# Ada tiles folded on VectorE, one round of column groups on TensorE, and the bands loaded in Down

### What is the reference?

```python
m = (jax.nn.silu(c) @ w_ada + b_ada).reshape(c.shape[0], 1, N_MOD, D_MODEL)
mc = (jax.nn.silu(c_ctx) @ w_ada + b_ada).reshape(1, 1, N_MOD, D_MODEL)

def swiglu(u, wi, wo):
    g, up = jnp.split(u @ wi, 2, axis=-1)
    return (jax.nn.silu(g) * up) @ wo

h = post(h, swiglu(pre(h, m, 0, 0), ffn_wi[0], ffn_wo[0]), m, 0, 1, 0.5)
...
o = latent_mix(u @ w_in, kv_c, cos, sin, qk_g, rpb, conv_w, rows)
h = post(h, o @ w_o, m, 3, 3, 1.0)
h = post(h, swiglu(pre(h, m, 6, 4), ffn_wi[1], ffn_wo[1]), m, 6, 5, 0.5)
```

### What was edited?

VectorE multiplies the first six of a tile's eight row blocks by each vector's values and adds them up, into two sums of 128 x 384 (`fold`: 12 instructions per tile). TensorE adds up the partitions of the two sums (with a column of ones, `one_at`) and multiplies the last two row blocks as before: four products, one round of column groups. The tile is loaded in two halves by GpSimd's queue; ScalarE neither loads it nor waits for its row products. VectorE's granules in these stages are unrolled. The bands of the first layer are loaded when the Up products are done, and most constants after them instead of in the setup.

```diff
-                    sp.dma_start(const[:, 0:P], a["const"][:, 0:P]).then_inc(first_loaded.sem, 16)
+                    sp.dma_start(const[:, 0:2 * P], a["const"][:, 0:2 * P]).then_inc(first_loaded.sem, 16)
...
-                            pe.wait_ge(const_loaded.sem, const_loaded.at(16))
...
-                    dve.wait_ge(gain_loaded.sem, gain_loaded.at(16 * 8))
-                    dve.tensor_scalar(head_gain[:, 0::2], head_gain[:, 0::2], HD ** -0.5, None, ALU.mult)
...
-                    act.dma_start(const[:, P:CONST_W], a["const"][:, P:CONST_W]).then_inc(const_loaded.sem, 16)
...
-            def load(self, act, layer, tile):
-                v = a["w_ada"][layer].rearrange("(k p) c -> p k c", p=P)
-                act.dma_start(ada_slot, v[:, :, ds(tile * ADA_COLS, ADA_COLS)]).then_inc(ada_loaded.sem, 16)
...
+            FOLDED, FIRST_PART = 6, 4
+
+            def gpsimd(self, pool):
+                first, rest = slice(0, self.FIRST_PART), slice(self.FIRST_PART, KD)
+                for g, (layer, tile) in enumerate(self.tiles):
+                    v = a["w_ada"][layer].rearrange("(k p) c -> p k c", p=P)[:, :, tile * ADA_COLS:(tile + 1) * ADA_COLS]
+                    if g > 0:
+                        pool.wait_ge(ada_folded.sem, ada_folded.at(2 * (self.FOLDED * (g - 1) + self.FIRST_PART)))
+                    pool.dma_start(ada_slot[:, first, :], v[:, first, :]).then_inc(ada_loaded.sem, 16)
+                    if g > 0:
+                        pool.wait_ge(ada_multiplied.sem, ada_multiplied.at(g))
+                    pool.dma_start(ada_slot[:, rest, :], v[:, rest, :]).then_inc(ada_rest_loaded.sem, 16)
...
+            def mark(self, dve):
+                dve.memset(one_at, 0.0).then_inc(ada_marked.sem, 1)
+                dve.wait_ge(ada_marked.sem, ada_marked.at(1))
+                dve.memset(one_at[:, 31:32], 1.0).then_inc(ada_marked.sem, 1)
...
+            def fold(self, dve, g):
...
-                act.wait_ge(ada_multiplied.sem, ada_multiplied.at(g + 1))
-                if not isinstance(g, int):
-                    layer, tile = self.tiles[0]
-                    self.load(act, layer, tile + 1 + g)
-                elif g + 1 < self.n:
-                    self.load(act, *self.tiles[g + 1])
+                if g > 0:
+                    dve.wait_ge(ada_multiplied.sem, ada_multiplied.at(g))
+                steps = 2 * self.FOLDED
+                for kk in range(self.FOLDED):
+                    if kk == 0:
+                        dve.wait_ge(ada_loaded.sem, ada_loaded.at(16 * (g + 1)))
+                    if kk == self.FIRST_PART:
+                        dve.wait_ge(ada_rest_loaded.sem, ada_rest_loaded.at(16 * (g + 1)))
+                    for s in range(2):
+                        c = act_c[:, kk, 30 + s:31 + s]
+                        if kk == 0:
+                            ins = dve.tensor_scalar(ada_folds[s], ada_slot[:, 0, :], c, None, ALU.mult)
+                        else:
+                            dve.wait_ge(ada_folded.sem, ada_folded.at(steps * g + 2 * kk + s - 1))
+                            ins = dve.scalar_tensor_tensor(out=ada_folds[s], in0=ada_slot[:, kk, :], scalar=c, in1=ada_folds[s],
+                                                           op0=ALU.mult, op1=ALU.add)
+                        ins.then_inc(ada_folded.sem, 1)
...
             def rows(self, pe, g):
                 if self.has(g):
-                    pe.wait_ge(ada_loaded.sem, ada_loaded.at(16 * (g + 1)))
-                    ada_rows(pe, self.ROW_BANKS[g // ADA_ROWS], ada_slot, g % ADA_ROWS, g % ADA_ROWS == 0,
-                             g in (ADA_ROWS - 1, self.n - 1)).then_inc(ada_multiplied.sem, 1)
+                    pe.wait_ge(ada_rest_loaded.sem, ada_rest_loaded.at(16 * (g + 1)))
+                    pe.wait_ge(ada_marked.sem, ada_marked.at(2))
+                    pe.wait_ge(ada_folded.sem, ada_folded.at(2 * self.FOLDED * (g + 1)))
+                    bank, r = self.ROW_BANKS[g // ADA_ROWS], g % ADA_ROWS
+                    terms = [(one_at[:, 31 - s - 2 * r:63 - s - 2 * r], ada_folds[s]) for s in range(2)]
+                    terms += [(act_c[:, kk, 30 - 2 * r:62 - 2 * r], ada_slot[:, kk, :]) for kk in range(self.FOLDED, KD)]
+                    for q, (rows_of, weights) in enumerate(terms):
+                        last = pe.matmul(ps[32 * q:32 * q + 32, bank, 0:ADA_COLS], rows_of, weights,
+                                         start=(r == 0), stop=(g in (ADA_ROWS - 1, self.n - 1)))
+                    last.then_inc(ada_multiplied.sem, 1)
...
+                act.wait_ge(ada_multiplied.sem, ada_multiplied.at(self.n))
...
+        FOLDS = Arena(ADA.start - 2 * ADA_COLS - 64)
+        one_at = FOLDS.take(64)
+        ada_folds = [FOLDS.take(ADA_COLS) for _ in range(2)]
...
+                beside(dve)
...
-                        if ada is not None:
-                            ada.scalar(act, g)
-                            if isinstance(g, int) and g == KF - 1:
-                                ada.copy(act)
+                        if ada is not None and not more and g == KF - 1:
+                            ada.copy(act)
...
-                    if ada is not None:
-                        ada.load(act, *ada.tiles[0])
                     norm.scalar(act, lambda g: high_of(0, g))
-                    with_lead(act, KF, 2, granule, most=Ada.LOOPED if ada is not None else KF)
+                    with_lead(act, KF, 2, granule)
...
+                        if ada is not None:
+                            ada.fold(dve, g + 1)
                     norm.vector(dve, lambda g: low_of(0, g))
-                    with_lead(dve, KF, 2, granule)
+                    if ada is not None:
+                        ada.mark(dve)
+                        ada.fold(dve, 0)
+                    with_lead(dve, KF, 2, granule, most=0 if ada is not None else None)
                     if ada is not None:
                         ada.sums(dve)
                         ada.vector(dve)
-                    down.vector(dve)
...
                 @block.gpsimd
                 def _(pool):
+                    if ada is not None:
+                        ada.gpsimd(pool)
                     if bands_of is not None:
+                        pool.wait_ge(prod.sem, prod.at(KF))
                         load_bands(pool, bands_of)
+                    if late:
+                        load_late(pool)
+                        pool.wait_ge(rest_loaded.sem, rest_loaded.at(16 * LATE_LOADS))
...
+        def query_gains(dve):
+            dve.wait_ge(rest_loaded.sem, rest_loaded.at(16 * LATE_LOADS))
+            dve.tensor_scalar(head_gain[:, 0::2], head_gain[:, 0::2], HD ** -0.5, None, ALU.mult)
+
+        def load_late(pool):
+            pool.dma_start(const[:, 2 * P:CONST_W], a["const"][:, 2 * P:CONST_W]).then_inc(rest_loaded.sem, 16)
```

More of the change, by code:

```diff
@@ L300, in two_blocks @@
         gelu_done = signal("gelu_done")
+        ada_rest_loaded, ada_folded, ada_marked = (signal(n) for n in ("ada_rest_loaded", "ada_rows_folded", "ada_row_marked"))
         ada_loaded, ada_multiplied, ada_copied, ada_turned, ada_summed, ada_taken = (signal(n) for n in (
             "ada_tile_loaded", "ada_tile_multiplied", "ada_rows_copied", "ada_columns_made", "ada_columns_summed", "ada_columns_taken"))
-        first_loaded, late_loaded, tokens_loaded, const_loaded, gain_loaded, x_squared, x_added, x_summed = (signal(n) for n in (
-            "first_vectors_loaded", "late_vectors_loaded", "tokens_loaded", "const_loaded", "gains_loaded", "x_squared", "x_squares_added", "x_summed"))
+        first_loaded, late_loaded, tokens_loaded, rest_loaded, x_squared, x_added, x_summed = (signal(n) for n in (
+            "first_vectors_loaded", "late_vectors_loaded", "tokens_loaded", "rest_loaded", "x_squared", "x_squares_added", "x_summed"))
         low_turned, low_copied, low_weight_loaded, gates_made, gates_biased, gates_softened, decays_summed, decays_made, keys_ended, ends_turned = (
@@ L713, in two_blocks @@
         class Ada:
-            LOOPED = 16
             ROW_BANKS, COLUMN_BANKS = (4, 5), (6, 7)
@@ L723, in __init__ @@
                 self.of_bank = [min(ADA_ROWS, self.n), self.n - ADA_ROWS]
-            def load(self, act, layer, tile):
-                v = a["w_ada"][layer].rearrange("(k p) c -> p k c", p=P)
-                act.dma_start(ada_slot, v[:, :, ds(tile * ADA_COLS, ADA_COLS)]).then_inc(ada_loaded.sem, 16)
-            def has(self, g):
-                return not isinstance(g, int) or g < self.n
-            def scalar(self, act, g):
+            FOLDED, FIRST_PART = 6, 4
[9 more added lines that the diff above has]
+                    pool.dma_start(ada_slot[:, rest, :], v[:, rest, :]).then_inc(ada_rest_loaded.sem, 16)
@@ L743, in rows, with has @@
+            def has(self, g):
+                return g < self.n
             def rows(self, pe, g):
                 if self.has(g):
```

(35 more changed lines are left out.)

### Where does the old version spend its time?

How to read it: one execution, slowest core, us unless ns; L and a number is a source line. 1 busy time by engine, 2 the same in 40 slices (tenths; PEclk the granted TensorE clock), 3 DMA queues, 4 the chain that set the end, 5 groups by cost and what they waited for, 6 DMA issues and landing times. The chain is left out here.

```text
span 2825.6 us, 39184 instructions
## 1 busy us (share of the span) xinstructions
PE 2664.2 (94%) x16436; PEld 2270.7 (80%) x16436; DVE 1303.4 (46%) x1660; ACT 1181.2 (42%) x1631; POOL 42.9 (2%) x81
## 2 busy tenths in 40 slices
PE   4999999999899999899999999989987899898999
PEld 2677786877577787688886889989976899898998
DVE  3222235545422233422236464457556576555674
ACT  3222225444422223423226454444556465453664
POOL 2000000000000000200000000000000000000000
PEclk8999999999999999999999999999998999898999
DMA  8666422211466623332222324544510354341453
GB/s 282 211 223 205 157 93 90 60 60 60 149 203 209 204 93 103 85 117 89 89 75 90 90 90 154 182 162 148 179 60 31 124 184 172 133 150 60 149 178 120
DMA packets 277545, 375.49 MB, mean 133 GB/s; under 512 B 11132, under 2 KB 232824, under 8 KB 277280
## 3 DMA queue, kind: packets, MB, share of 16 engines
q1 hardware_dynamic: 228592, 300.50, 31.8%
q10 hardware_dynamic: 46576, 69.26, 7.4%
q0 software_dynamic: 2240, 3.75, 0.8%
HBM read 372.34 MB, written 1.16 MB: 132 GB/s over the span
## 5 line engine op out<-in xcount | busy, mean ns | idle before, releaser
L491 PE MATMUL ps<-uh,wh 128*128 128x256 f32 (+1 forms) x4128 | 1386.1, 336 | 58.6 <-DVE ul L859 38.3
L492 PE MATMUL ps<-ul,wh 128*128 128x256 f32 (+1 forms) x4128 | 1370.4, 332 | 0.0
L493 PE MATMUL ps<-uh,wl 128*128 128x256 f32 (+1 forms) x4128 | 1368.5, 332 | 0.0
L491 PEld LDWEIGHTS ps<-uh,wh 128*128 128x128 f32 x4128 | 795.4, 193 | 171.9 <-issue 54.6
L482 DVE TENSOR_TENSOR wl<-ring,wh 128x2048 fp32r<-128x2048 f32 x210 | 477.5, 2275 | 869.8 <-ACT wh L477 768.6
L493 PEld LDWEIGHTS ps<-uh,wl 128*128 128x128 f32 x4128 | 795.5, 193 | 72.1
L492 PEld LDWEIGHTS ps<-ul,wh 128*128 128x128 f32 x4128 | 796.5, 193 | 68.6 <-issue 0.7
L477 ACT ACTIVATE wh<-ring 128x2048 fp32r<-128x2048 f32 x156 | 298.5, 1914 | 686.1 <-PE ps L493 374.4
L1073 DVE TENSOR_TENSOR wl<-ring,wh 128x2048 fp32r<-128x2048 f32 x66 | 151.3, 2293 | 318.8 <-ACT uh L1091 281.7
L1070 ACT ACTIVATE wh<-ring 128x2048 fp32r<-128x2048 f32 x66 | 126.4, 1915 | 336.0 <-PE ps L493 316.6
L1553 ACT ACTIVATE wh<-ring 128x2048 fp32r<-128x2048 f32 (+2 forms) x38 | 69.9, 1841 | 117.2 <-PE ps L493 110.4
(11 more groups left out here) (344 smaller groups left out, 2028.6 us busy)
## 6 DMA issues: line engine op xcount, KB each, us to landing
ring<-in_ffn_wi_dram SPq DMA_DIRECT2D x88, 1024.0 KB, 7.5
arena<-in_w_ada_dram ACTq DMA_DIRECT2D x42, 1536.0 KB, 6.7
ring<-in_ffn_w_up_dram SPq DMA_DIRECT2D x44, 1024.0 KB, 7.1
ring<-in_ffn_wo_dram SPq DMA_DIRECT2D x20, 2048.0 KB, 7.8
ring<-in_ab_w_in_dram SPq DMA_DIRECT2D x13, 2048.0 KB, 8.3
ring<-in_ffn_w_down_dram SPq DMA_DIRECT2D x10, 2048.0 KB, 8.0
ring<-in_c_w_in_dram SPq DMA_DIRECT2D x6, 2048.0 KB, 7.9
ring<-in_w_in_dram SPq DMA_DIRECT2D x20, 512.0 KB, 6.1
```

What stands on the lines that cost most here:

```text
L491: pe.matmul(to, sh, mh, start=start and n == 0, stop=False)
L492: pe.matmul(to, sh, ml, start=False, stop=False)
L493: mm = pe.matmul(to, sl, mh, start=False, stop=stop and last)
```

### How fast was the old version?

| | us |
|---|---|
| median of 3 runs | 2822.56 (2822.06 to 2827.99) |
| the profiled execution | 2827.39 |
| its span in the profile | 2825.6 |
| TensorE matmul busy | 2664.2 (94%) |
| VectorE busy | 1303.4 (46%) |
| ScalarE busy | 1181.2 (42%) |
| GpSimd busy | 42.9 (2%) |

### What happened to the run time?

Faster: a run takes 1.1% less time than it did.

| | us |
|---|---|
| changed kernel, median of 4 runs | 2794.65 (2793.42 to 2795.69) |
| kernel before, median of 4 runs | 2824.87 (2822.06 to 2827.99) |
| ratio | 0.9892, 95% interval 0.9878 to 0.9906 |
| span of the changed kernel's profile | 2792.6 |
| VectorE busy / GpSimd busy | 1553.3 / 111.4 |

The account below looks back on a forecast made before the run. The prediction took TensorE to bound the Up products of the first two feed-forward stages. It summed 27 + 3 - 8 - 5 = 17 us, plus 2 to 3 from the bands, to 2803 us, range 2787 to 2823.

Parts of the forecast that it names:

- the halved row products: Up products of the first two feed-forward stages: one round of column groups goes, about 0.65 us per tile, 27 us for 42.
- The fold: VectorE's new work per tile, 6.2 to 6.6 us; too long in granules with ScalarE's table load first, charged 8 us.
- The setup: Before the first Up product: about 1 MB of constants leaves a saturated DMA, 3 us less.
- The first fold of the first stage: First feed-forward stage's start: nothing hides it, but it replaces a wait for the tile, part of 14.5 us.
- the bands: First layer's bands, moved to Down, no longer compete with the first tiles: 2 to 3 us gained.
- The first fold of the second stage: Second feed-forward stage's start: the first fold has nothing to hide under and adds about 5 us.
- the largest term: The saved round of row products on TensorE: about 0.65 us for each of 42 tiles, 27 us.

### Why the prediction held, and which terms were off

The main cause of the 30 us is the halved row products; the setup's 8.0 us come second. From 100 to 300 us TensorE is busy for all of the 200 us, before and after, so its own work sets the granule (the work on 128 Up columns and one tile), and a tile held it for 1.42 us in two rounds of column groups; one round holds it for 0.78. The granule went from 12.57 to 11.89 us. With only a second round added back, its columns all zeros, the kernel took 2822.44 instead of 2794.65 us, and was 27.7 us behind at the end of the second feed-forward stage. The forecast was 0.65 us per tile and 27 us for 42 tiles.

The Trainium skill's "TensorE: Matmul & The Clock Gate", section "Why this matters for your kernels", says that products whose outputs lie in different groups of 32 PSUM partitions run at the same time. The trace agrees: a tile's four products stand in it as two pairs that start 0.01 us apart, at 141.53 and 141.54, and take 0.52 us each; both pairs come once more at 141.88 and 141.89.

That ScalarE no longer waits for the row products, and that GpSimd's queue brings the tile in halves, gained nothing per tile by itself: with all this kept and the fold taken out the granule was 12.57 us again. That kernel took 2812.10 us where the kernel before took 2826.84 beside it, because its first Up product still came at 48.37 us and the wait for the second tile stayed away. ScalarE's freedom seems to be what makes room for the fold; this is read from rows and no run tested it alone. ScalarE began to round 2.28 us after the start of the row products before (102.33 to 104.61) and begins 0.10 us after it now (129.64 to 129.74). From 129.64, rounding, split and gating are over at 134.50 and the fold at 140.53, 1.0 us before it is wanted.

Four terms were off, and they cancel in part:

- The fold was charged 0.2 us per tile, 8 us in all, because it would not fit in the granules in which ScalarE first loads its table. It costs nothing there: TensorE waits for the fold only at the first tile of each stage. The fold itself was sized well (6.03 us against 6.2 to 6.6). What failed is the place of the table load for the rounding. Before, ScalarE made it only when it could have rounded, at 129.72, and rounded at 131.02. In the changed kernel it makes it at 108.37, in its idle time, and rounds at 117.85; VectorE splits from 119.80 on, as in granules without a load. A second load of 1.28 us stands behind the rounding in both kernels (132.95 and 119.78) and delays no split. Which part of the change moved the first one was not tried.
- The setup was to gain 3 us, the time of 1 MB on a saturated DMA. The DMA was not saturated: from 20 to 30 us of the kernel before it moved 193 GB/s, in the changed kernel 373. The setup gained 8.0: the first Up product moved from 56.16 to 48.16 us. With the 1 MB alone put back it came 2.1 us later, with all nine loads that the change moves out of the setup 7.0. The term left out is the eight small loads, 54 KB in pieces of 4 to 128 bytes. Put back alone, they made the setup's last row product 5.6 us later.
- The first fold of the first stage was to take the place of a wait for the tile, at no cost. It is a wait of 6.2 us on the first tile, where there was none, and the next tile's granule then took 14.44 us instead of 11.89, since TensorE's granted clock was 0.50 for its first 5 us. The wait of 4.85 us for a tile was on the second (9.6 of the 14.5 us that the forecast took it from stood in the setup), and it is gone. It is gone without the fold too, and with those nine loads back in the setup, which points to the bands or the new queue (neither was tried alone). The two waits, with the lower clock after each, nearly cancel: from the first Up product to the third tile's row products it is 46.2 us before (56.16 to 102.33) and 45.8 after (48.16 to 93.96), where two saved rounds and the bands should have made it about 3.8 less.
- The first fold of the second stage was to cost 5 us; TensorE waited 1.4 us for it, since it still had products left when VectorE's last input was made. From the first Up product to the first row products it took 16.86 us instead of 14.52, so the cost is about 2.3 us.

In the sum, of the profiles' spans: about 20 us forecast, 8 more for the fold that fits, 5 more in the setup, 2.7 more at the second stage's first fold, about 1 more on the other tiles (0.68 us each instead of 0.65), and 3.4 less at the start of the first stage, which is 33 us (2825.6 to 2792.6; the medians differ by 30.2). So the largest term was right, and the other terms together were 13 us too low.

The Trainium skill's "DMA: Bandwidth & Descriptors", section "Specifications", asks for pieces of 512 bytes or more for full rate and says that smaller ones make the engine read, modify and write. The trace agrees that pieces below that cost far more than their bytes: 1,476 packets under 512 B in 10 us go with 231 instead of 373 GB/s. It does not show what the engines do with them.

### What carries over to other kernels?

Where an engine limits every granule, shift work to an engine only as long as that work ends before it is wanted, and read the room from the trace: start of its inputs to the point where the limiting engine asks, here 6.0 us of work with 1.0 us to spare. The first granule of a stage has no such room, so count its wait apart, and with it the lower clock after it (here a wait of 6.2 us and about 2.5 us more in the next granule). Keep loads of 4 to 128 byte pieces out of a stretch in which DMA sets the pace, before thinking of large ones; this case had eight of them against one large load, and did not tell the size of the pieces from the number of loads.

### What was not expected of the hardware?

54 KB in small pieces slowed a stream of large loads more than 1 MB did (5.6 against 2.1 us at the setup's last row product), and while they ran the DMA engines' busy share fell from nine tenths or more to three to six tenths, at 92 to 142 GB/s for 4 us. What held the engines in that time stays open.
